# Regrouping the preceding-half stage of a hybrid encoder layer: fused series and sums, squares two tiles ahead, maps one tile sooner, roots before casts, three weight conversions later

### What does this kernel compute?

```python
h = rms_norm(x, norm1_g); proj = h @ w_in          # u_A | v_A | x_B | gate_A | gate_B
y_a = gelu(u) * (Ws_masked @ layer_norm(gelu(v)) + bs)          # blocks of 128 frames
# S5: state h[t] = ab*h[t-1] + B u[t], complex, 32 groups of 64 states, over all 8192 frames
#   ab = exp((lr + i*li) * exp(log_dt));  y = Re(C h) + d*u;  y_b = glu(gelu(y))
m = sigmoid(g_a) * (y_a @ w_branch_a) + sigmoid(g_b) * (y_b @ w_branch_b)
x = x + m @ w_out
h2 = rms_norm(x, norm2_g)
x = x + (silu(h2 @ w_ffn_gate) * (h2 @ w_ffn_up)) @ w_ffn_down
return rms_norm(x, norm_f_g)
```

### What does the change do?

- Two power series on VectorE go from two instructions a term to one.
- `prev_sums` writes both products into one buffer `p12` and sums them by one reduction of twice the length (`As` carries the minus sign), without the subtraction.
- ScalarE squares the rows two tiles ahead, behind the evictions, in place of one tile ahead and before them.
- The first `R` comes after four tiles in place of five; the two bias products come behind the fourth tile.
- The table of powers `Pc`, `Ps`, with `bghT` and `Dm`, moves from before the sums to behind those of tile 1.
- GpSimd's four `v_rstd` come ahead of the casts f3, f4, f5, glu.
- The conversions of ("d", 1, 0..2) move from the preceding tiles to behind the cast of glu, the other three to the tiles 2, 4 and 6.

```diff
-    p1 = AL.get([8, 2, 32], F32)
-    p2 = AL.get([8, 2, 32], F32)
+    p12 = AL.get([8 * 2, 2, 32], F32).rearrange("p (g f) j c -> p g f j c", f=2)
...
     def s_prev(i, q, k):
-        return 4 * (4 * i + q) + k
+        return 3 * (4 * i + q) + k
...
-            if 1 <= i <= 6:
-                convert(("d", (i - 1) // 3, (i - 1) % 3))
+            if i in (2, 4, 6):
+                convert(("d", 0, i // 2 - 1))
...
         cast(("f", 0), ("f", 2))
-        v_rstd(0, 0)
-        cast(("f", 3), ("f", 4))
-        for b in range(1, 4):
+        for b in range(4):
             v_rstd(0, b)
-        cast(("f", 5), ("glu",))
+        cast(("f", 3), ("f", 4), ("f", 5), ("glu",))
+        convert(*[("d", 1, i) for i in range(3)])
         cast(("mA", 0), ("mB", 0), ("mA", 1), ("mB", 1), ("wo", 0))
...
+        prev_tile(3)
         pe.wait_ge(V_ws, 1)
         pe.wait_ge(P_set, 5)
         for h in range(2):
             free(("bias", h))
             pe.matmul(bank(("bias", h)), ones_bf, wsT[:, 4 * h:4 * h + 4, :].rearrange("p g i -> p (g i)"),
                       start=True, stop=True).then_inc(E_bias, 1)
-        for i in range(3, 5):
-            prev_tile(i)
         pe.wait_ge(A_Rd, 8)
         for i in range(NTILES):
             for q in range(4):
                 R(i, q, U_prev[i])
-                if i + 5 < NTILES:
-                    transpose_norm(4 * (i + 5) + q)
-            if i + 5 < NTILES:
-                pe.wait_ge(A_ev, 4 * (i + 5) + 4)
-                xB(i + 5, wBg)
+                if i + 4 < NTILES:
+                    transpose_norm(4 * (i + 4) + q)
+            if i + 4 < NTILES:
+                pe.wait_ge(A_ev, 4 * (i + 4) + 4)
+                xB(i + 4, wBg)
...
         def prev_out(i):
             for b in range(4):
-                if i + 1 < NTILES:
-                    prev_square(i + 1, b)
-                else:
-                    norm1_square(0, b)
-            for b in range(4):
                 if i:
                     norm_out(4 * i + b, hTa, E_x, 4 * i)
                 else:
                     norm_out(4 * i + b, hTa)
             if i + 1 < NTILES:
                 prev_scale(i + 1)
+                for b in range(4):
+                    if i + 2 < NTILES:
+                        prev_square(i + 2, b)
+                    else:
+                        norm1_square(0, b)
...
         for b in range(4):
             prev_square(0, b)
         prev_scale(0)
+        for b in range(4):
+            prev_square(1, b)
...
-        ts_(dt, yy, 1.0 / 12.0, 1.0, M, A)
+        ts_(dt, yy, 1.0 / math.factorial(12))
         for kk in range(11, 0, -1):
-            tt_(dt, dt, yy, M)
-            ts_(dt, dt, 1.0 / kk, 1.0, M, A)
+            stt_(dt, dt, 1.0 / math.factorial(kk), yy, A, M)
+        ts_(dt, dt, 1.0, None, A)
...
-        more(v.memset(Pc[:, :, 0], 1.0))
-        more(v.memset(Ps[:, :, 0], 0.0))
-        more(v.tensor_tensor(out=Pc[:, :, 1], in0=Wc[:, :, 32], in1=rk[:, :, 32], op=M))
-        tt_(Ps[:, :, 1], Ws[:, :, 32], rk[:, :, 32], M)
-        doublings(Pc, Ps, 15)
...
-            v.tensor_tensor(out=p1, in0=P, in1=bc(Ac), op=M).then_inc(V_s, 1)
-            v.tensor_tensor(out=p2, in0=Q, in1=bc(As), op=M).then_inc(V_s, 1)
+            v.tensor_tensor(out=p12[:, :, :, 0, :], in0=P, in1=bc(Ac), op=M).then_inc(V_s, 1)
+            v.tensor_tensor(out=p12[:, :, :, 1, :], in0=Q, in1=bc(As), op=M).then_inc(V_s, 1)
             v.wait_ge(V_s, at(2))
-            v.tensor_tensor(out=p1, in0=p1, in1=p2, op=S).then_inc(V_s, 1)
-            v.wait_ge(V_s, at(3))
-            v.tensor_reduce(out=Kst[:, 8 * q:8 * q + 8, 2 * i:2 * i + 2], in_=p1, axis=mybir.AxisListType.X,
-                            op=A).then_inc(V_s, 1)
+            v.tensor_reduce(out=Kst[:, 8 * q:8 * q + 8, 2 * i:2 * i + 2], in_=p12.rearrange("p g f j c -> p g f (j c)"),
+                            axis=mybir.AxisListType.X, op=A).then_inc(V_s, 1)
...
             if i == 1:
+                more(v.memset(Pc[:, :, 0], 1.0))
+                more(v.memset(Ps[:, :, 0], 0.0))
+                more(v.tensor_tensor(out=Pc[:, :, 1], in0=Wc[:, :, 32], in1=rk[:, :, 32], op=M))
+                tt_(Ps[:, :, 1], Ws[:, :, 32], rk[:, :, 32], M)
+                doublings(Pc, Ps, 15)
...
                 v.memset(e4, 0.0).then_inc(V_tab, 1)
                 v.wait_ge(A_C, 2)
                 v.wait_ge(E_mr, 8)
```

More of the change, by code:

```diff
@@ L1 @@
+import math
+import ml_dtypes
 import numpy as np
-import ml_dtypes
 import concourse.bass as bass
@@ L311, in s_prev @@
     def s_prev(i, q, k):
-        return 4 * (4 * i + q) + k
+        return 3 * (4 * i + q) + k
     def s_start(k):
-        return 16 * NTILES + k
+        return 12 * NTILES + k
     def s_own(tt, q, k):
-        return 16 * NTILES + 8 + NOP * (4 * tt + q) + k
+        return 12 * NTILES + 8 + NOP * (4 * tt + q) + k
     load_no, used_by = {}, []
@@ L376, in build_program @@
         count_bank(("MR", u), A_Rd, u + 1)
+    count_prev_tile(3)
     for h in range(2):
         count_bank(("bias", h), V_bias, 4 * h + 4)
-    for i in range(3, 5):
-        count_prev_tile(i)
     count_load(("wB", 0), E_x, 4 * NTILES + 4)
@@ L385, in build_program @@
             count_R(i, q)
-            if i + 5 < NTILES:
-                count_bank(("n", 4 * (i + 5) + q), A_ev, 4 * (i + 5) + q + 1)
-        if i + 5 < NTILES:
-            count_xB(i + 5)
+            if i + 4 < NTILES:
+                count_bank(("n", 4 * (i + 4) + q), A_ev, 4 * (i + 4) + q + 1)
+        if i + 4 < NTILES:
+            count_xB(i + 4)
         if i == 3:
@@ L942, in pe_program @@
         free(("sw",))
-        pe.wait_ge(V_s, s_prev(NTILES - 1, 3, 4))
+        pe.wait_ge(V_s, s_prev(NTILES - 1, 3, 3))
         pe.wait_ge(L_ws, 80)
@@ L1322, in dve_program @@
         stt_(wi, li2, 1.0 / 256.0, dt, M, M)
[L1323 to L1327, removed]
+        ts_(ru, wq, 1.0 / 120.0)
+        for kk in (4, 3, 2, 1):
+            stt_(ru, ru, 1.0 / math.factorial(kk), wq, A, M)
         ts_(pi2, wi, 0.2)
@@ L1439, in dve_program @@
         more(v.tensor_tensor(out=Ac, in0=Wc[:, :, 0:32], in1=rk[:, :, 0:32], op=M))
-        more(v.tensor_tensor(out=As, in0=Ws[:, :, 0:32], in1=rk[:, :, 0:32], op=M))
+        more(v.scalar_tensor_tensor(out=As, in0=Ws[:, :, 0:32], scalar=-1.0, in1=rk[:, :, 0:32], op0=M, op1=M))
         v.wait_ge(E_bias, 2)
@@ L1669, in dve_program @@
             if i == 1:
+                more(v.memset(Pc[:, :, 0], 1.0))
[3 more added lines that the diff above has]
+                doublings(Pc, Ps, 15)
+                v.wait_ge(L_g, 16)
+                ts_(bghT, bgluT, 0.5)
+                v.wait_ge(L_id, 32)
+                tt_(Dm[0:16], ident_f[0:16, 0:16].unsqueeze(1).to_broadcast([16, 32, 16]),
+                    dcol[0:16, :].unsqueeze(2).to_broadcast([16, 32, 16]), M)
+                v.memset(e4, 0.0).then_inc(V_tab, 1)
                 v.wait_ge(A_C, 2)
```

### What did one profiled run look like?

One profiled execution on the slowest core, in us unless ns is written; L12 is line 12 of the kernel. 1 busy time (PEld: TensorE's weight loads), 2 busy tenths in 40 slices (PEclk: granted clock), 3 DMA queues, 4 the chain that ended last, 5 costly groups with the idle time before them and its releaser, 6 DMA issues.

```text
span 2160.2 us, 33911 instructions; the slowest of 8 cores (2132.6 to 2160.2 us)
## 1 busy us (share of the span) xinstructions
PE 1951.8 (90%) x10980; PEld 938.4 (43%) x10980; DVE 1134.9 (53%) x2083; ACT 673.8 (31%) x1131; POOL 249.3 (12%) x389
## 2 busy tenths in 40 slices
PE   2557565878999999999999999999999999999897
PEld 1334322333444444444444444444444444444443
DVE  7837766516355644655374627471738164725412
ACT  5653221331143213331333133412341144213210
POOL 5752010110011000100010001000110011000000
PEclk9777788899999999999999999999999999999999
DMA  8995795889765456445655455546553655464442
GB/s 196 207 187 130 126 229 116 244 158 226 240 215 173 150 166 223 149 155 165 210 172 175 142 183 203 156 145 197 190 188 109 206 206 165 137 178 173 145 133 103
DMA packets 167385, 376.58 MB, mean 174 GB/s; under 512 B 111408, under 2 KB 111792, under 8 KB 135856
## 3 DMA queue, kind: packets, MB, share of 16 engines
q1 hardware_dynamic: 162176, 340.85, 50.0%
q0 software_dynamic: 5040, 33.56, 10.0%
HBM read 351.57 MB, written 62.13 MB: 192 GB/s over the span
## 4 chain that ended last, share of the span: by engine, by line
PE 83%; DMA 5%; DVE 5%; issue 3%; ACT 3%; SPq 1%; POOL 1%; DVEq 0%; ACTq 0%; POOLq 0%
PE ps L881 14%; PE ps L1041 14%; PE ps L1024 13%; PE ps L1017 13%; PE ps L822 5%; PE ps L998 5%; PE ps L976 5%; PE ps L813 4%; PE ps L983 2%; DMA arena<-w_f 2%; PE ps L871 1%; DMA arena<-x_prev 1%; PE ps L801 1%; ACT arena L1090 1%; ACT arena L1061 1%
## 5 line engine op out<-in xcount | busy, mean ns | idle before, releaser
L881 PE MATMUL ps<-arena 128*128 128x512 bf16 x1536 | 345.2, 383 | 16.3 <-ACT arena L1139 8.9
L1024 PE MATMUL ps<-arena 128*128 128x512 bf16 x1408 | 336.2, 382 | 13.5 <-DMA arena<-w_f 13.5
L1017 PE MATMUL ps<-arena 128*128 128x512 bf16 x1408 | 338.4, 384 | 9.6 <-DMA arena<-w_f 8.1
L1041 PE MATMUL ps<-arena 128*128 128x512 bf16 x1408 | 305.2, 379 | 0.0
L696 POOL TENSOR_TENSOR arena<-arena 128x1 f32<-128x1 f32 x160 | 51.5, 322 | 1621.7 <-ACT arena L1061 1424.5
L1273 ACT ACTIVATE arena<-ps 128x512 f32<-128x512 f32 x176 | 104.4, 597 | 428.6 <-PE ps L1017 398.3
L881 PEld LDWEIGHTS ps<-arena 128*128 128x128 bf16 x1536 | 149.5, 99 | 195.6 <-issue 27.7
L1061 ACT ACTIVATE arena<-arena 128x1024 bf16<-128x1024 f32 x160 | 169.0, 1056 | 166.0 <-DVE arena L1658 100.6
L1738 DVE TENSOR_TENSOR arena<-arena,ps 128x512 bf16<-128x512 f32 x176 | 119.9, 686 | 187.7 <-PE ps L1024 177.3
L1024 PEld LDWEIGHTS ps<-arena 128*128 128x128 bf16 x1408 | 138.3, 98 | 182.8 <-issue 18.9
L1017 PEld LDWEIGHTS ps<-arena 128*128 128x128 bf16 x1408 | 135.8, 99 | 168.8 <-issue 17.9
(11 more groups left out here) (149 smaller groups left out, 2046.6 us busy)
## 6 DMA issues: line engine op xcount, KB each, us to landing
arena<-w_d SPq DMA_DIRECT2D x193, 1024.0 KB, 6.5
arena<-w_f POOLq DMA_DIRECT2D x24, 1024.0 KB, 16.4
w_d<-arena SPq DMA_DIRECT2D x23, 1024.0 KB, 15.3
arena<-w_d SPq DMA_DIRECT2D x35, 512.0 KB, 5.4
arena<-x_prev SPq DMA_DIRECT2D x32, 512.0 KB, 12.4
arena<-x_own SPq DMA_DIRECT2D x32, 512.0 KB, 6.2
out<-arena SPq DMA_DIRECT2D x32, 512.0 KB, 2.7
arena<-w_d SPq DMA_DIRECT2D x16, 768.0 KB, 7.3
```

The source lines that it names most:

```text
L881: t = pe.matmul(bank(key), w[:, k, i * 128:(i + 1) * 128], hTa[:, k, :], start=(k == 0), stop=(k == 7))
L1017: t = pe.matmul(bank(key), w[:, k, ff * 128:(ff + 1) * 128], hTb[:, k, :], start=(k == 0), stop=(k == 7))
L1024: t = pe.matmul(bank(key), w[:, k, ff * 128:(ff + 1) * 128], hTb[:, k, :], start=(k == 0), stop=(k == 7))
L1041: t = pe.matmul(bank(("d", tt, h, b)), act[:, f, b * 128:(b + 1) * 128], w[:, fi, :], start=(f == 0), stop=(f == NF - 1))
```

### How fast was the old version?

| what | value |
|---|---|
| median, and lowest, of 3 runs | 2159.52, 2159.41 us |
| the profiled execution's own time | 2162.17 us |
| its span on the slowest core | 2160.2 us |
| PE busy | 1951.8 us, 90% |
| DVE busy | 1134.9 us, 53% |
| ACT busy | 673.8 us, 31% |
| POOL busy | 249.3 us, 12% |
| L1061 (ACT squares), mean | 1056 ns |

### What was predicted before the run?

Bounds: TensorE waiting for ScalarE up to the first maps, VectorE's sums from tile 2 on. Gains of 19 + 12 + 6.5 + 7 - 11, about 34 us, less 3 us for the conversions, gave 2128 us, between 2104 and 2150.

### Faster or slower?

Change in run time: +0.57%.

The kernel after takes 2172.83 us in the median against 2159.47 us before: 1.0057 of it, with a 95% interval of 1.0041 to 1.0074. By that ratio it is slower by some 12 us, where 2128 us had been forecast. In some executions the cores of one die ran at a lower granted clock and took longer; ratios and intervals are of the others alone.

A forecast was written before the change was run, and what follows sets the result against it.

The forecast's parts named there:

- The first step that failed: Tile 0: three conversions queue in GpSimd ahead of the merge's weights; 3 us taken off the gain.
- the slack of the ring of weight slots: Tile 0: the ring's slack should hide most of the conversions' added DMA work, leaving 3 us of cost.
- about 20 us: Tile 0: full DMA work added by the moved conversions, marked as an estimate.
- The prediction's rival to the slow side: Conversions delay merge and gate weights by their whole length while DMA paces the preceding tiles: 2168 us; no separate chance given.
- The second step that failed: First 320 us: the gains from maps, squares and sums, less the power table's cost, simply add up.
- 19 us from maps one tile sooner: Preceding tiles: first maps one tile sooner let VectorE's sums begin about 19 us earlier.
- 12 from the squares: Before the first maps: squares behind the evictions take 4.2 us out of each of three tiles, some 12 us.
- 6.5 from shorter sums: From tile 2 on: one reduction replaces two steps, saving 0.27 us a sum, 6.5 us over 24 sums.
- 11 for the table of powers: VectorE's sums: the moved power table costs 9.5 us there, 11 us with the small items.
- 7 from the roots: Second normalization of v: roots ahead of casts take most of ScalarE's 10.87 us wait, say 7 us.
- The price of a sum: VectorE's sums: 1.59 us of subtraction and short reduction become one reduction, 1.22 us and 0.1 us gap.

### Why was the prediction wrong?

**The main cause of the slowdown** is that the y of own tile 0 (the output of the state space, which the GLU product needs) now makes its round trip through DRAM while GpSimd's queue of converting copies keeps the same 16 DMA engines full. Its two copies went from 7.80 and 6.82 us to 15.34 and 15.44 us on the slowest core. TensorE's wait for y went from 15.3 to 32.5 us (means of the eight cores), and it is on the chain that sets the end. The queue is full for two reasons, and each was taken away alone. With the three weight conversions back among the tiles of the preceding stage the wait was 16.3 us. With them late but GpSimd's roots of v (branch A's layer norm) back between its converting weight loads, the casts, it was 23.5 us, since two of these then went out some 20 us ahead of the rest and not next to them; the time fell to 1.0012 [1.0000, 1.0023] of before, clear of the 1.0057 [1.0041, 1.0074] of the whole change. The conversions moved alone, in the kernel before, gave a wait of 24.5 us and a ratio of 1.0037 [1.0007, 1.0067]. So the conversions are needed for the loss, and the order of roots and casts nearly doubles it.

The Trainium skill, "DMA: Bandwidth & Descriptors", section "Queues, rings and completion order", says that each DMA engine takes turns between the queue rows that have work, packet by packet. The trace agrees: from 377 to 383 us after, GpSimd's queue sent 187 packets and SyncE's 185. Yet the shares were not equal: in that stretch GpSimd's packets held 1.00 MB and y's 0.02 MB, and over the whole first leg GpSimd's queue had 89.2% of the engines' time and SyncE's 9.0%. So how long y is held up goes by how much GpSimd's queue still has to move: with the roots back between the casts the first copy took 12.88 us and the second 7.48. That both took twice their time after the change is not a fixed price.

**The first step that failed** is the one that took off only 3 us for the three conversions moved to tile 0, because the slack of the ring of weight slots should hide most of their work. That work was put at about 20 us, which no row gives; the conversions took 42.6 to 54.3 us from issue to landing. For the weights the step held: TensorE waits 19.7 us for the FFN's gate and up weights against 19.3 before (means of the eight cores), and not at all for the merge's. What had no slack was y, which shares the DMA engines and no queue with the conversions, and which was not looked at. With the whole change the move cost 16.2 us of wait there (32.5 against 16.3 with the conversions back) and gave 5.8 us in the preceding tiles. The prediction's rival to the slow side, 2168 us, had the conversions hold back the merge and gate weights. That its number came near is luck: those were the wrong victims.

**The second step that failed** is the sum of the front, up to `xB` of own tile 0, the product that opens the own half: 19 us from maps one tile sooner, 12 from the squares, 6.5 from shorter sums, less 11 for the table of powers, 26.5 us in all. Own `xB` came 3.8 us sooner. This is the larger share of the miss: 22.7 of some 45 us between forecast and measured time lie here, and 19.4 between own `xB` and the GLU product (a gain of 4 us forecast there, 7 from the roots less 3 for the conversions; 15.4 lost).

- The maps (the first `R`) did come sooner, by 17.6 us. But adding this to the rest took VectorE's sums for the only bound behind them. One x tile less ahead of the maps is one x tile more behind the 30 us in which VectorE makes the power table and `Om` and frees no PSUM bank. TensorE stood 20.18 us there, where it had stood 8.98 before; it then had that tile to do, and began the KT table, which needs what VectorE made there, 1.6 us sooner than before. VectorE in turn waited 18.09 us for TensorE.
- The table's 11 us were priced about right and need not have been paid. Before, the table stood ahead of a wait of 20.59 us in which VectorE had nothing to do. After, VectorE waited 23.81 us for the bias product just ahead of the sums. With the table put there, KT table and own `xB` came 8.8 and 8.9 us sooner and the ratio was 1.0003 [0.9989, 1.0016], with the loss at y still in it.
- The 12 us for the squares did not come ahead of the maps. Two tiles ahead, ScalarE waits for loads of x, 37.7 us against 12.8 before, with evictions behind it. With the squares put back the first maps were at 108.4 us against 110.1. They paid later: with the squares put back own `xB` was 5.6 us later.
- The price of a sum was right: 1.32 us for the new reduction against 1.59 for the two steps that it replaces. How much of the 6.5 us over 24 sums reached own `xB` no run tells, since VectorE waited 18.09 us for TensorE among them.

**The roots** of v, put ahead of the casts, were given 7 us. With the conversions back, the stretch from own `xB` to the GLU is 124.0 us against 125.9 before, so some 2 us are left for them: ScalarE's wait at the second normalization of v, 10.87 us for VectorE, went, and the third one grew from 9.03 to 13.61 us.

What the runs leave open is how far the shares in the time can be parted: the kernel with the conversions back is at 1.0026 [1.0000, 1.0051], which overlaps the interval of the whole change, though its GLU begins 11.5 us earlier. The shares are read from these starts, in one profiled execution of each kernel. No run had the table early and the conversions back together, and none had the fused series or sums, or the maps one tile sooner, alone.

### What carries over to other kernels?

A transfer that is moved off a crowded stage lands in another one. Look there for every copy on the critical chain, whichever queue issues it, and price the move by that copy's time with the DMA engines full beside it and not by the slack of the queue that is moved.

When two engines hand work to and fro in fixed orders, work put ahead on one is not a gain until it is also ahead of the next long block of the other. Follow each term to the next point where both meet, here the KT table, before adding it up; and put moved work into a wait that the trace shows, as the 23.8 us in front of the bias.

### What did the runs show of the hardware that was not expected?

The same 512 KB copies of y took 7.80 and 6.82 us with the DMA share at 0.66, and 15.34 and 15.44 us at 1.01: twice the time, though the DMA engines were then moving 177 GB/s against 126. The two queues took turns in packets and not in time: from 377 to 383 us SyncE's sent 185 packets to GpSimd's 187, with 0.02 MB to 1.00 MB. Of the 4193 packets of SyncE's queue in the second leg, 4008 went in its last 5 us, when GpSimd's queue was almost empty. With a shorter queue beside them the first leg alone was stretched, to 12.41 or 12.88 us, and the second took 7.84 or 7.48 us.

In the kernel before, own `xB` begins at 240.6 to 249.3 us on the eight cores, a spread of 8.7 us. With three of the conversions taken out of the preceding tiles and nothing else changed it begins at 240.5 to 241.9 us on all of them. But after the whole change, with the same conversions taken out, the spread is 10.2 us, and it falls to 2.9 us with the squares put back as well; with the conversions in the preceding tiles and the squares two tiles ahead it is 17.5 us. So what looks like a difference between cores comes with either of the two, in one profiled execution of each kernel; why it does is not shown.
